# Block 1's running maxima spread over the partitions by DMA instead of by products on TensorE

## The chip, the cores and the metric

The kernel runs on one core of a Trainium2 chip. Five engines work side by side: TensorE (PE, with its weight loads PEld), VectorE (DVE), ScalarE (ACT), GpSimd (POOL) and SyncE (SP, which here only issues DMAs). The metric is the device time of one execution in microseconds, the median of several runs. Below, "layer 0" and "layer 1" are the two layers of block 1.

## The reference, cut to what matters

Two blocks of two layers each work on 256 tokens of width 1024, all in float32. Block 1's layer projects the normalised input with `w_in` into mLSTM inputs (q, k, v, output gate, two gates), and into q, k, v of a dilated attention. Block 2 has a gated mixer and ends in a mixture of eight experts. The change touches the mLSTM of block 1 alone:

```python
b = jnp.cumsum(lf, axis=-1)
dmat = jnp.where(lower, b[..., :, None] - b[..., None, :] + li[..., None, :], NEG_INF)
m_t = jnp.maximum(a, jnp.max(dmat, axis=-1))
s = jnp.einsum("bhnqd,bhnkd->bhnqk", q, k) * jnp.exp(dmat - m_t[..., None])
...
h = num / jnp.maximum(jnp.abs(den), jnp.exp(-m_t))[..., None]
```

The kernel does not go chunk by chunk. For each of 4 heads and 2 directions it forms the whole matrix of decay weights, exp(ga[s] - gmax[t]), over 256 tokens. `ga` is the input gate less the cumulated forget gate, and `gmax` its running maximum. Tokens that may not be seen get a weight of 0, by a mask of 2^100 that is added to `gmax` inside the exponent.

## The kernel before

Weights come from memory in units of 128x2048 floats (four slabs of 128x512), by DMAs that SP issues. Each unit is split into a high part `w_hi` (ACT, L729) and a low part `w_lo` (DVE, L1128). A slab step on PE is six matmuls of 128x512 (L2150 to L2152, three for each half of the tokens). A chunk of W_in is eight slab steps over `kt` = 0 to 7, and there are seven chunks, `c` = 0 to 6. The program of each engine is written out by hand, in order, and the engines meet at semaphores. Small work of block 1 is set between slab steps by `inside_w_in(c, kt)` (L2447).

What happens around the change, in each layer:

- DVE's `mlstm_gates` (L1356) makes `gcum`, `ga`, `gmax` and `gm` as rows on 4 partitions (one for each head), with 2 directions x 256 tokens each. It also splits `gmax` into `gmax_hi` and `gmax_lo` (L1372, L1373). It raises `ag_made`.
- Pool's `rotary` (L592) turns q and k of the attention (`aqk` to `art`), in two halves of six operations, and raises `rotated`; then Pool clears `kz` (L640). In layer 0 it then clears a table in device memory by 32 DMAs, one after the other (L646).
- In chunk 4, PE runs `decays` (L2349), which turns `ga` and `gm` into columns. Then it runs turns (L2224) of `qk` at kt 1 and of `art` at kt 2 and kt 4, and `logits(0)` at kt 6. Last before each slab step it runs `weights(kt)` (L2360): six matmuls that spread row `h` of `gmax` over 128 partitions in a PSUM bank and add the mask, 256 + 128 columns.
- ACT's `decay_weights(n)` (L821) takes the exponential of that bank into `wexp[n]`, n = 0 to 7.
- In chunks 5 and 6 the eight attention heads follow each other, one for every two slab steps. PE turns the exponentials (`turn_p`, L2405) and forms the next `logits`; DVE multiplies by the counts (`turned`, L1672, into `pts`) and takes the next maximum (`peak`, L1662); ACT takes the exponential (`head_exp`, L840); PE forms the output (`attend`, L2417). Between these steps DVE makes the taps of the convolution (L1647, L1649), low parts and evictions (L1633).
- `scores(h)` on PE and `decayed(h)` on DVE (L1700), from the end of chunk 6 on, use `wexp`.

Of the kernel before, what the change touches and what calls it, by code (L numbers as in the profile page):

```python
# [234 lines left out]
def masks():  # L235
# [14 lines left out]
    "pool_step": (3, 0, 0, 0, 0, 0),  # L250
    "rotated": (1, 0, 0, 0, 0, 0),
# [19 lines left out]
    "dve_step": (48, 114, 0, 0, 0, 8),  # L271
# [35 lines left out]
    "w_full": (8, 0, 0, 0, 0, 0),  # L307
# [19 lines left out]
def program(nc, t, debug=()):  # L327

    with ExitStack() as ctx:
# [54 lines left out]
        table = nc.dram_tensor("table", (2 * NE * P, D), F32).ap()  # L384

# [32 lines left out]
        gmax_hi, gmax_lo = (at(f"gmax_{n}", y_at + 2 * S * i, [MH, 2, S], F32R) for i, n in enumerate(("hi", "lo")))  # L418
# [62 lines left out]
        head_r = masks_r[0:MH, 6 * P:(6 + MH) * P]  # L481
# [95 lines left out]
        def _(pool):  # L577
# [14 lines left out]
            def rotary():  # L592

                for tt in range(TT):
                    src = aqk[:, tt, :].rearrange("p (h two c) -> p h two c", two=2, c=32)
# [18 lines left out]
            for layer in range(DEPTH):  # L614
# [22 lines left out]
                rotary()  # L637

                pool.wait_ge(*me.at(s.rotated, 1))
                pool.memset(kz[:, :, :], 0.0).then_inc(*me.up(s.kz_zero))  # L640
                if layer == 0:
# [72 lines left out]
        def _(act):  # L714
# [106 lines left out]
            def decay_weights(n):  # L821

                h, d = divmod(n, 2)
                act.wait_ge(*me.next(s.w_full))
                for region, (lo, hi) in enumerate(((0, 256), (256, 384))):
                    st = region if d == 0 else 1 - region
                    o = 64 + d * 8 + st * 4 + h
                    op = act.activation(wexp[n][:, lo:hi], bank[6 + n % 2][:, lo:hi], ACT.Exp, scale=-1.0,
                                        bias=small[:, o:o + 1])
                op.then_inc(*me.up(s.w_exp))  # L830
# [17 lines left out]
            for layer in range(DEPTH):  # L848
# [57 lines left out]
                for n in range(4):  # L906
                    decay_weights(n)
                high(12)
                for n in range(4, 7):
                    decay_weights(n)  # L910
                head_exp(0)
                decay_weights(7)
# [4 lines left out]
                head_exp(1)  # L917
                high(14)
                head_exp(2)
                head_exp(3)  # L920
# [3 lines left out]

                head_exp(5)
                act.wait_ge(*me.next(s.conv_made))
                act.activation(conv[:, :, :], conv[:, :, :], ACT.Silu).then_inc(*me.up(s.silu_made))
                head_exp(6)
                high(16)
# [186 lines left out]
        def _(dve):  # L1116
# [239 lines left out]
            def mlstm_gates():  # L1356
# [15 lines left out]
                link(dve.tensor_copy(gmax_hi[:, :, :], gmax[:, :, :]))  # L1372
                dve.tensor_tensor(gmax_lo[:, :, :], gmax[:, :, :], gmax_hi[:, :, :].bitcast(F32), ALU.subtract)  # L1373
# [223 lines left out]
            for layer in range(DEPTH):  # L1597
# [187 lines left out]
                taps(1, 1)  # L1785
                normalise(0, 3).then_inc(*me.up(s.normed))
# [346 lines left out]
        def _(pe):  # L2133
# [226 lines left out]
            def weights(n):  # L2360

                h, d = divmod(n, 2)
                b = bank[6 + n % 2]
                if n == 1:
                    pe.wait_ge(*me.next(s.am_made))
                if n >= 2:
                    pe.wait_ge(*me.at(s.w_exp, n - 1))
                sel = head_r[:, h * P:(h + 1) * P]
                mask = late[:, d * P:(d + 1) * P]


                pe.matmul(b[:, 0:S], sel, gmax_hi[:, d, :], start=True, stop=False)
                pe.matmul(b[:, 0:S], sel, gmax_lo[:, d, :], start=False, stop=False)
                o = d * P
                pe.matmul(b[:, o:o + P], ident_r, mask, start=False, stop=True)
                q0 = P * (1 - d)
                pe.matmul(b[:, S:S + P], sel, gmax_hi[:, d, q0:q0 + P], start=True, stop=False)
                pe.matmul(b[:, S:S + P], sel, gmax_lo[:, d, q0:q0 + P], start=False, stop=False)
                pe.matmul(b[:, S:S + P], ident_r, mask, start=False, stop=True).then_inc(*me.up(s.w_full))

# [538 lines left out]
```

## Time and profile before

| | us |
|---|---|
| median of 3 runs | 2090.98 (2087.89 to 2093.93) |
| the profiled execution | 2083.31 |
| its span | 2081.5 |

The times come from the runs of the kernel alone. The profile is of one execution, so a time worked out from rows is set against 2083.31 first. The columns of the timeline are: start in us from the start of the span, length in us, engine, line, operation, output<-inputs, shapes, count, and in brackets the idle time before it with what ended it. Matmuls are pipelined: two that start 0.23 us apart are shown as 0.39 us long, so their starts tell the pace.

### The profile page before, as it was taken

The page shows a single profiled execution, that of the slowest core. Times are in us where ns is not written, and L with a number is a line of the kernel's source. Part 1 is how long each engine was busy: PE and PEld are TensorE (multiplying, and loading weights), DVE is VectorE, ACT ScalarE, POOL GpSimd, SP SyncE. Part 2 cuts the span into 40 slices and gives each one's busy share as a digit, 9 for nine tenths or more (in the row PEclk, how much of TensorE's full clock was granted, in tenths as well). Part 3 has the DMA queues.
Part 4 walks back from the last instruction along what each step waited for, and adds up shares of the span by engine and source line. Part 5 has one row for each costly group of instructions (what it writes and reads, how often), then busy time and mean ns, then how long its engine had stood idle before and what let it go on. Part 6 is the DMA issues. An engine that isn't in the chain of part 4 may idle for free.

```text
span 2081.5 us, 24041 instructions
## 1 busy us (share of the span) xinstructions
PE 2035.6 (98%) x9640; PEld 1678.1 (81%) x9640; DVE 1576.3 (76%) x1553; ACT 1199.8 (58%) x1075; POOL 126.5 (6%) x134
## 2 busy tenths in 40 slices
PE   8999999999999999999999999999999999999996
PEld 6888888888888787887877878888787888878885
DVE  6687654787655676446779888888888988888897
ACT  5455443454544454434537767777777767777774
POOL 1511000500000101000001000000000000000100
PEclk9999999999999999999999999999999999999998
DMA  6446455424555445554449989898999989899994
GB/s 251 148 171 230 175 189 182 142 102 142 191 184 199 159 160 206 190 186 169 162 142 370 381 352 398 336 416 334 417 369 363 393 341 415 333 417 374 398 402 178
DMA packets 82211, 554.97 MB, mean 267 GB/s; under 512 B 9504, under 2 KB 9664, under 8 KB 18480
## 3 DMA queue, kind: packets, MB, share of 16 engines
q1 hardware_dynamic: 73952, 525.43, 66.2%
q0 software_dynamic: 8144, 27.95, 3.6%
q8 instruction: 79, 1.29, 0.2%
q14 instruction: 36, 0.29, 0.0%
HBM read 538.14 MB, written 15.20 MB: 266 GB/s over the span
## 4 chain that ended last, share of the span: by engine, by line
PE 86%; DVE 7%; DMA 4%; ACT 2%; issue 1%; SPq 0%; DVEq 0%; ACTq 0%
PE bank L2150 13%; PE bank L2152 13%; PE bank L2151 13%; PE bank L2753 13%; PE bank L2755 13%; PE bank L2754 13%; DMA raw<-in_weights 4%; DVE w_lo L1128 3%; PE bank L2224 2%; PE bank L2248 2%; ACT w_hi L729 1%; PE bank L2417 1%; PE bank L2389 1%; DVE x_lo L1166 1%; PE bank L2634 0%
## 5 line engine op out<-in xcount | busy, mean ns | idle before, releaser
L1128 DVE TENSOR_TENSOR w_lo<-raw,w_hi 128x2048 fp32r<-128x2048 f32 x497 | 1122.3, 2294 | 223.1 <-ACT w_hi L729 222.6
L729 ACT ACTIVATE w_hi<-raw 128x2048 fp32r<-128x2048 f32 x497 | 926.9, 1912 | 149.9 <-PE bank L2152 85.1
L2150 PE MATMUL bank<-w_hi,x_hi 128*128 128x512 f32 x944 | 376.6, 399 | 8.6 <-DVE x_lo L1261 3.8
L2152 PE MATMUL bank<-w_lo,x_hi 128*128 128x512 f32 x944 | 368.7, 391 | 0.0
L2151 PE MATMUL bank<-w_hi,x_lo 128*128 128x512 f32 x944 | 367.8, 390 | 0.0
L2753 PE MATMUL bank<-w_hi,xe_hi 128*128 128x512 f32 x896 | 354.1, 395 | 9.7 <-DVE w_lo L1128 9.7
L2755 PE MATMUL bank<-w_lo,xe_hi 128*128 128x512 f32 x896 | 349.5, 390 | 0.0
L2754 PE MATMUL bank<-w_hi,xe_lo 128*128 128x512 f32 x896 | 349.0, 389 | 0.0
L2150 PEld LDWEIGHTS bank<-w_hi,x_hi 128*128 128x128 f32 x944 | 177.4, 188 | 46.2 <-issue 7.4
L2152 PEld LDWEIGHTS bank<-w_lo,x_hi 128*128 128x128 f32 x944 | 177.2, 188 | 38.1
L2753 PEld LDWEIGHTS bank<-w_hi,xe_hi 128*128 128x128 f32 x896 | 168.3, 188 | 48.5 <-issue 9.1
L2151 PEld LDWEIGHTS bank<-w_hi,x_lo 128*128 128x128 f32 x944 | 177.6, 188 | 33.6
L2755 PEld LDWEIGHTS bank<-w_lo,xe_hi 128*128 128x128 f32 x896 | 168.2, 188 | 35.8
L2754 PEld LDWEIGHTS bank<-w_hi,xe_lo 128*128 128x128 f32 x896 | 168.4, 188 | 33.3
L2753 PE MATMUL bank<-w_hi,he_hi 128*128 128x512 f32 x448 | 177.4, 396 | 0.0
L2755 PE MATMUL bank<-w_lo,he_hi 128*128 128x512 f32 x448 | 174.8, 390 | 0.0
L2754 PE MATMUL bank<-w_hi,he_lo 128*128 128x512 f32 x448 | 174.5, 390 | 0.0
L2150 PE MATMUL bank<-w_hi,h_hi 128*128 128x512 f32 x344 | 134.7, 392 | 1.1 <-DVE w_lo L1128 1.1
L2152 PE MATMUL bank<-w_lo,h_hi 128*128 128x512 f32 x344 | 134.0, 389 | 0.0
L2151 PE MATMUL bank<-w_hi,h_lo 128*128 128x512 f32 x344 | 133.9, 389 | 0.0
L2755 PEld LDWEIGHTS bank<-w_lo,he_hi 128*128 128x128 f32 x448 | 84.1, 188 | 17.9
L815 ACT ACTIVATE he_hi<-bank 128x512 fp32r<-128x512 f32 x56 | 33.5, 599 | 111.4 <-PE bank L2248 111.4
(361 smaller groups left out, 1788.9 us busy)
## 6 DMA issues: line engine op xcount, KB each, us to landing
raw<-in_weights SPq DMA_DIRECT2D x497, 1024.0 KB, 6.4
table<-ws_t POOLq DMA_DIRECT2D x32, 256.0 KB, 2.8
rows_in<-table POOLq DMA_DIRECT2D x7, 512.0 KB, 12.5
table<-rows_out POOLq DMA_DIRECT2D x7, 512.0 KB, 9.3
raw<-in_weights SPq DMA_DIRECT2D x8, 256.0 KB, 6.8
x<-in_x SPq DMA_DIRECT2D x2, 512.0 KB, 6.6
gb<-in_ln_mix_g POOLq DMA_DIRECT2D x2, 512.0 KB, 4.0
gb<-in_ln_mix_b POOLq DMA_DIRECT2D x2, 512.0 KB, 6.2
```

The source lines that it names most:

```text
L729: act.activation(w_hi[splits.slot(body, step, k)][:, :], raw[slot][:, :], ACT.Copy).then_inc(*me.up(s.hi_made))
L815: act.activation(dest, bank[4 + tbanks.slot(me.body, me.step, me.group)][:, :], ACT.Copy).then_inc(*me.up(s.t_hi))
L1128: dve.tensor_tensor(w_lo[slot][:, :], raw[slot][:, :], w_hi[high][:, :].bitcast(F32), ALU.subtract)\
L1166: op = dve.scalar_tensor_tensor(out=lo[:, k, :], in0=b[:, j * S:(j + 1) * S], scalar=src[:, o:o + 1], in1=hi[:, k, :].bitcast(F32), op0=AL ...
L2150: pe.matmul(out, hi[:, place, rows], w_hi[high][:, cols], start=first, stop=False)
L2151: pe.matmul(out, lo[:, place, rows], w_hi[high][:, cols], start=False, stop=False)
L2152: mm = pe.matmul(out, hi[:, place, rows], w_lo[low][:, cols], start=False, stop=last)
L2224: op = pe.transpose(bank[4 + slot][:, o:o + P], src(2 * i + j, tt), ident)
L2248: op = pe.transpose(b[:, j * P:(j + 1) * P], src(j), ident)
L2753: pe.matmul(out, hi[:, kt // 4, rows], w_hi[high][:, cols], start=kt == 0, stop=False)
L2754: pe.matmul(out, lo[:, kt // 4, rows], w_hi[high][:, cols], start=False, stop=False)
L2755: mm = pe.matmul(out, hi[:, kt // 4, rows], w_lo[low][:, cols], start=False, stop=kt == kts - 1)
```

## The change

The running maxima no longer go through PE. Pool waits for `ag_made` and stores `gmax` (4 x 512 floats) into a buffer `peaks` in device memory. After the first half of `rotary` it reads them back by two DMAs that give every partition two heads' rows, into `gmax_rows`, which lies on the buffer `y`. After the second half and the clearing of `kz`, Pool adds the mask with 16 additions of 128x128. For every `n` one writes the third block of `wexp[n]` and one changes `gmax_rows` in place. ACT's `decay_weights` reads these, and the eight calls stand at other places in ACT's order. DVE drops the two operations that made `gmax_hi` and `gmax_lo`, and waits for four of the exponentials before it writes its first outputs into `y`. PE drops `weights`.

```diff
-        gmax_hi, gmax_lo = (at(f"gmax_{n}", y_at + 2 * S * i, [MH, 2, S], F32R) for i, n in enumerate(("hi", "lo")))
+        gmax_rows = at("gmax_rows", y_at, [P, 2, 2, 512])
+        head_rows = [gmax_rows[:, h % 2, 1 - h // 2, :] for h in range(MH)]
...
-            def rotary():
+            def rotary(between):
 
                 for tt in range(TT):
+                    if tt:
+                        between()
...
-                rotary()
+                pool.wait_ge(*me.at(s.ag_made, 1))
+                pool.dma_start(peaks[:, :], gmax[:, :, :].rearrange("p a b -> p (a b)")).then_inc(*me.up(s.peaks_stored, 16))
+
+                def spread_peaks():
+
+                    pool.wait_ge(*me.at(s.peaks_stored, 16))
+                    for half in range(2):
+                        pool.dma_start(gmax_rows[:, :, 1 - half, :], peaks[2 * half:2 * half + 2, :].partition_broadcast(P))\
+                            .then_inc(*me.up(s.peaks_spread, 16))
+
+                rotary(spread_peaks)
 
                 pool.wait_ge(*me.at(s.rotated, 1))
                 pool.memset(kz[:, :, :], 0.0).then_inc(*me.up(s.kz_zero))
+                pool.wait_ge(*me.at(s.peaks_spread, 32))
+                pool.wait_ge(s.masks_made.sem, 1)
+                for n in range(2 * MH):
+                    h, d = divmod(n, 2)
+                    mask = late[:, d * P:(d + 1) * P].bitcast(F32)
+                    own, other = (slice(d * S + i * P, d * S + (i + 1) * P) for i in (d, 1 - d))
+                    pool.tensor_tensor(wexp[n][:, S:S + P], head_rows[h][:, other], mask, ALU.add)
+                    op = pool.tensor_tensor(head_rows[h][:, own], head_rows[h][:, own], mask, ALU.add)
+                op.then_inc(*me.up(s.late_added))
...
-                act.wait_ge(*me.next(s.w_full))
+                if n == 0:
+                    act.wait_ge(*me.next(s.late_added))
...
+                    src = head_rows[h][:, d * S:(d + 1) * S] if region == 0 else wexp[n][:, lo:hi]
+                    op = act.activation(wexp[n][:, lo:hi], src, ACT.Exp, scale=-1.0, bias=small[:, o:o + 1])
...
-                link(dve.tensor_copy(gmax_hi[:, :, :], gmax[:, :, :]))
-                dve.tensor_tensor(gmax_lo[:, :, :], gmax[:, :, :], gmax_hi[:, :, :].bitcast(F32), ALU.subtract)
...
+                dve.wait_ge(*me.at(s.w_exp, 4))
                 normalise(0, 3).then_inc(*me.up(s.normed))
...
-                if c == 4:
-                    weights(kt)
```

ACT's calls, before: 0 to 3 after `high(11)`, 4 to 6 after `high(12)`, 7 after `head_exp(0)`. Now: 0 and 1 after `head_exp(1)`, 2 and 3 after `head_exp(2)`, 4 and 5 before `head_exp(5)`, 6 and 7 before `high(16)`.

PE in chunk 4 of layer 0, around the first turn of `art`, before:

```order
L2224 MATMUL bank<-const,art 128x128 x8
L2372 MATMUL bank<-gmax_hi,masks_r 128x256
L2373 MATMUL bank<-gmax_lo,masks_r 128x256
L2375 MATMUL bank<-masks_r 128x128
L2377 MATMUL bank<-gmax_hi,masks_r 128x128
L2378 MATMUL bank<-gmax_lo,masks_r 128x128
L2379 MATMUL bank<-masks_r 128x128
L2150 MATMUL bank<-w_hi_54,x_hi 128x512
```

and now (L2251 is the turn, L2177 to L2179 the slab step):

```order
L2251 MATMUL bank<-const,art 128x128 x8
L2177 MATMUL bank<-w_hi_54,x_hi 128x512
L2178 MATMUL bank<-w_hi_54,x_lo 128x512
L2179 MATMUL bank<-w_lo_179,x_hi 128x512
L2177 MATMUL bank<-w_hi_54,x_hi 128x512
```

The six products are gone, and the slab step follows the turn directly. ACT in layer 0, from the seventh exponential of decay weights to the second `head_exp`, before (L828 is `decay_weights`, L840 `head_exp`, L729 a high part):

```order
L828 ACTIVATE wexp_121<-bank,small 128x256
L828 ACTIVATE wexp_121<-bank,small 128x128
L840 ACTIVATE pa<-bank,small 128x256 x2
L828 ACTIVATE wexp_122<-bank,small 128x256
L828 ACTIVATE wexp_122<-bank,small 128x128
L883 ACTIVATE av<-bank,small 128x8x64
L729 ACTIVATE w_hi_54<-raw_172 128x2048
L840 ACTIVATE pa<-bank,small 128x256 x2
```

and now, from the first `head_exp` to the third (L854 is `decay_weights`, L865 `head_exp`, L753 a high part):

```order
L865 ACTIVATE pa<-bank,small 128x256 x2
L908 ACTIVATE av<-bank,small 128x8x64
L753 ACTIVATE w_hi_54<-raw_171 128x2048
L865 ACTIVATE pa<-bank,small 128x256 x2
L854 ACTIVATE wexp_114<-gmax_rows,small 128x256
L854 ACTIVATE wexp_114<-wexp_114,small 128x128
L854 ACTIVATE wexp_115<-gmax_rows,small 128x256
L854 ACTIVATE wexp_115<-wexp_115,small 128x128
L753 ACTIVATE w_hi_55<-raw_172 128x2048
L865 ACTIVATE pa<-bank,small 128x256 x2
```

The calls stand behind the second `head_exp` now, ahead of the high part and of the third. Pool in layer 0, from the end of the first rotary half, now (before, no DMA stood between the halves, and the clearing of `ws_t` followed that of `kz`):

```order
L611 TENSOR_TENSOR art<-art,kz 128x16x32
L649 DMA gmax_rows<-peaks 128x2x512 x2
L606 TENSOR_TENSOR art<-aqk,const 128x16x32
L607 TENSOR_TENSOR art<-aqk,const 128x16x32
L608 TENSOR_TENSOR kz<-aqk,const 128x512
L609 TENSOR_TENSOR kz<-aqk,const 128x512
L610 TENSOR_TENSOR art<-art,kz 128x16x32
L611 TENSOR_TENSOR art<-art,kz 128x16x32
L655 MEMSET kz 128x2048
L662 TENSOR_TENSOR wexp_114<-gmax_rows,masks_r 128x128
L663 TENSOR_TENSOR gmax_rows<-gmax_rows,masks_r 128x128
```

The last two rows come eight times. What moved is that two DMA issues stand ahead of the second rotary half, and sixteen additions behind the clearing of `kz`.

## Rows read from the trace of the kernel before

**Rows 1.** The page: busy us of each engine, share, instructions.

```profile
PE 2035.6 (98%) x9640; PEld 1678.1 (81%) x9640; DVE 1576.3 (76%) x1553; ACT 1199.8 (58%) x1075; POOL 126.5 (6%) x134
```

**Rows 2.** Windows, layer 0: stretch, length, busy us by engine, clock, DMA.

```profile
65.00:92.50 27.50, 27.50 (x144) 21.28 (x144) 16.59 (x30) 12.26 (x23) 13.12 (x13) 1.00 0.35 133
92.50:122.50 30.00, 30.00 (x176) 25.85 (x174) 28.32 (x55) 15.39 (x19) 4.51 (x9) 1.00 0.50 177
```

**Rows 3.** Timeline of PE, end of chunk 3 and start of chunk 4.

```profile
61.43 1.03 PE L2224 MATMUL bank<-const,qk 128*128 128x128 f32 x8
62.22 0.48 PE L2150 MATMUL bank<-w_hi,x_hi 128*128 128x512 f32 x1
...
65.14 1.05 PE L2356 MATMUL bank<-const,ga 4*128 4x4 f32 x8
...
66.95 0.36 PE L2372 MATMUL bank<-gmax_hi,masks_r 4*128 4x256 f32 x1
```

**Rows 4.** Timeline of PE around one call of `weights`.

```profile
76.57 0.39 PE L2152 MATMUL bank<-w_lo,x_hi 128*128 128x512 f32 x1
76.89 0.38 PE L2372 MATMUL bank<-gmax_hi,masks_r 4*128 4x256 f32 x1
...
78.38 0.40 PE L2151 MATMUL bank<-w_hi,x_lo 128*128 128x512 f32 x1
```

**Rows 5.** Timeline of PE: turn of `art`, logits, `turn_p`, `attend` of head 3.

```profile
73.19 1.03 PE L2224 MATMUL bank<-const,art 128*128 128x128 f32 x8
...
85.86 0.59 PE L2389 MATMUL bank<-kz,aq_t 128*128 128x256 f32 x2
...
87.05 0.38 PE L2372 MATMUL bank<-gmax_hi,masks_r 4*128 4x256 f32 x1
...
92.46 0.60 PE L2405 MATMUL bank<-const,pa 128*128 128x128 f32 x4
...
110.99 1.00 PE L2417 MATMUL bank<-av,pts 128*128 128x65 f32 x8
```

**Rows 6.** Timeline of Pool: end of the rotation and clearing of `kz`.

```profile
68.22 3.20 POOL L605 TENSOR_TENSOR art<-art,kz 128x512 f32<-128x512 f32 x1
71.38 1.27 POOL L606 TENSOR_TENSOR art<-art,kz 128x512 f32<-128x512 f32 x1
72.71 1.80 POOL L640 MEMSET kz<- 128x2048 f32 x1
```

**Rows 7.** Timeline of DVE, layer 0.

```profile
45.20 0.68 DVE L1373 TENSOR_TENSOR gmax_lo<-gmax,gmax_hi 4x512 fp32r<-4x512 f32 x1
...
67.77 2.52 DVE L1128 TENSOR_TENSOR w_lo<-raw,w_hi 128x2048 fp32r<-128x2048 f32 x1 [1.77 <-ACT w_hi L729]
...
80.26 3.48 DVE L1766 COPY kz<-bank 64x256 f32<-64x256 f32 x8 [4.02 <-PE bank L2224]
83.78 1.67 DVE L1649 SCALAR_TENSOR_TENSOR conv<-ct,pc,conv 128x256 f32<-128x256 f32 x4
87.23 0.69 DVE L1662 TENSOR_REDUCE small<-bank 128x2 f32<-128x512 f32 x1 [1.78 <-PE bank L2391]
...
92.73 0.75 DVE L1633 TENSOR_SCALAR av<-bank,small 128x512 f32<-128x512 f32 x1 [0.83 <-PE bank L2152]
...
110.14 0.68 DVE L1672 TENSOR_TENSOR pts<-bank,const 128x512 f32<-128x512 f32 x1
```

**Rows 8.** Timeline of ACT: `decay_weights`, a high part, the third `head_exp`.

```profile
71.96 0.73 ACT L828 ACTIVATE wexp<-bank,small 128x256 f32<-128x256 f32 x2 [0.70 <-PE bank L2379]
...
95.85 1.92 ACT L729 ACTIVATE w_hi<-raw 128x2048 fp32r<-128x2048 f32 x1
100.67 0.84 ACT L840 ACTIVATE pa<-bank,small 128x256 f32<-128x256 f32 x2 [2.91 <-DVE small L1664]
```

**Rows 9.** Pool's broadcasts: group by line (busy, mean ns); the page's landing times.

```profile
L587 POOL DMA_DIRECT2D gb<-in_ln_mix_g x2 | 1.1, 557 | 144.9 <-PE bank L2224 144.9
...
gb<-in_ln_mix_b POOLq DMA_DIRECT2D x2, 512.0 KB, 6.2
```

More of the change, by code:

```diff
@@ L250 @@
     "pool_step": (3, 0, 0, 0, 0, 0),
+    "peaks_stored": (16, 0, 0, 0, 0, 0),
+    "peaks_spread": (32, 0, 0, 0, 0, 0),
+    "late_added": (1, 0, 0, 0, 0, 0),
     "rotated": (1, 0, 0, 0, 0, 0),
@@ L270 @@
     "gw_low": (1, 2, 0, 0, 0, 0),
-    "dve_step": (48, 114, 0, 0, 0, 8),
+    "dve_step": (47, 114, 0, 0, 0, 8),
     "rs_in": (3, 12, 0, 0, 0, 1),
@@ L306 @@
     "am_full": (1, 0, 0, 0, 0, 0),
-    "w_full": (8, 0, 0, 0, 0, 0),
     "st_full": (4, 0, 0, 0, 0, 0),
@@ L384, in program @@
         table = nc.dram_tensor("table", (2 * NE * P, D), F32).ap()
+        peaks = nc.dram_tensor("peaks", (MH, 2 * S), F32).ap()
         pad(APART)
@@ L480, in program @@
         ident_r, far, late = masks_r[:, 0:P], masks_r[:, P:4 * P], masks_r[:, 4 * P:6 * P]
-        head_r = masks_r[0:MH, 6 * P:(6 + MH) * P]
         def sem(name):
@@ L827, in decay_weights @@
                     o = 64 + d * 8 + st * 4 + h
-                    op = act.activation(wexp[n][:, lo:hi], bank[6 + n % 2][:, lo:hi], ACT.Exp, scale=-1.0,
-                                        bias=small[:, o:o + 1])
+                    src = head_rows[h][:, d * S:(d + 1) * S] if region == 0 else wexp[n][:, lo:hi]
+                    op = act.activation(wexp[n][:, lo:hi], src, ACT.Exp, scale=-1.0, bias=small[:, o:o + 1])
                 op.then_inc(*me.up(s.w_exp))
@@ L905, in _ @@
                 act.activation(small[:, 96:112], small[:, 80:96], ACT.Exp, scale=-1.0).then_inc(*me.up(s.em_made))
-                for n in range(4):
-                    decay_weights(n)
                 high(12)
-                for n in range(4, 7):
-                    decay_weights(n)
                 head_exp(0)
-                decay_weights(7)
                 act.wait_ge(*me.at(s.pads, 1))
@@ L917, in _ @@
                 head_exp(1)
+                decay_weights(0)
+                decay_weights(1)
                 high(14)
                 head_exp(2)
+                decay_weights(2)
+                decay_weights(3)
                 head_exp(3)
@@ L923, in _ @@
                 evict(v[:, 0, :, 0:MD], MH)
+                decay_weights(4)
+                decay_weights(5)
                 head_exp(5)
@@ L928, in _ @@
                 head_exp(6)
+                decay_weights(6)
+                decay_weights(7)
                 high(16)
@@ L2358, in decays @@
                 op.then_inc(*me.up(s.am_full))
[L2360 to L2379, printed above, removed]
             def logits(h):
@@ L2397, in turn_p @@
                 pe.wait_ge(*me.at(s.att_exp, h + 1))
-                if h == 0:
-                    pe.wait_ge(*me.at(s.w_exp, 2 * MH))
-                else:
+                if h:
                     pe.wait_ge(*me.at(s.pts_made, h))
```

## Prediction, made before the changed kernel had run

> **What bounds the kernel now.** I read the busy table first. PE counts as busy for 98% of the span, DVE for 76%, ACT for 58%, POOL for 6% [rows 1]. A busy PE says little, since its matmuls overlap; so I looked at the stretches of block 1 by windows. The edit sits in the fifth chunk of W_in and touches the two chunks after it. In the fifth chunk (65 to 92.5 us) PE is busy throughout, and DVE for 16.6 of 27.5 us. In the next stretch (92.5 to 122.5 us) PE is busy throughout again, but DVE now for 28.3 of 30 us [rows 2]. The reader is to see two engines there, PE that never rests and DVE close behind it. The second layer has the same picture some 337.4 us later, so I work everything out in the first layer and double it.
>
> To see how close, follow one hand-over. The DVE product that makes `pts` of head 3 starts at 110.14 and takes 0.68, so it ends at 110.82; PE uses it at 110.99 [rows 5, 7]. The slack is 0.17 us. PE's order is the bound up to about 92 us, and from there PE and DVE are bounds together. The table of waits names nobody that PE waits for between 60 and 145 us, which fits: each thing arrives just in time.
>
> **What PE loses.** `weights(n)` is six small matmuls, eight times a layer. The last matmul of one slab step starts at 76.57, the first of the six at 76.89, and the second matmul of the next slab step at 78.38 [rows 4]. From 76.57 to 78.38 are 1.81 us; without the six these would be two ordinary starts, 2 x 0.24 = 0.5 (1.46 us of a slab step over its six matmuls, below). So one call costs 1.3 us of PE. Checked over the whole chunk: from 66.95 (the first such matmul) to 92.46 (the first of `turn_p`) are 25.5 us [rows 3, 5]. Without the calls there would be eight slab steps of 1.46 (two of them fill 62.22 to 65.14), three turns of 0.79 (61.43 to 62.22) [rows 3] and the logits of 1.2 us (85.86 to 87.05) [rows 5], together 15.2. So PE would have 10.3 us less, if nothing else held it; 8 x 1.3 gives 10.6. I take 10.6 us a layer as the most that PE can win.
>
> **What holds PE in chunk 4.** I walk the new order with the durations of before. The 16 gate transposes run from 65.14 to 66.95 [rows 3]. Then a slab step (to 68.4), the turn of `qk` (69.2), a slab step (70.7). Now PE wants `art`, for which Pool must have finished the rotation. Before, Pool's last rotary operation ended at 71.38 + 1.27 = 72.65, and PE began that turn at 73.19 [rows 5, 6], half a microsecond later; nobody waited. Pool's part is not shorter now. It gets one small DMA issue ahead of the rotation and two in the middle. An issue from Pool with a broadcast source takes about 0.56 us [rows 9], so the second half starts 1.1 to 1.7 us later. Against that, its first half starts 1.1 us sooner, since DVE drops two operations in front of the last `aqk` eviction (the one shown takes 0.68) [rows 7]. Moreover the fifth operation of that half takes 3.20 us and the same one after it 1.27 [rows 6]: it ran against DVE's low part that starts at 67.77 [rows 7], and that one stays where it is. So I leave the end of the rotation at 72.65, with 71.6 and 74.0 as bounds (the lower one because PE's turn also needs the `ct` copies behind that low part).
>
> The Trainium skill, page "SBUF — State Buffer", section "Who interferes with whom", says that a DVE instruction with two SBUF inputs and a GpSimd instruction that reads SBUF hold one shared port in turn, each for its whole length. The trace agrees by [rows 6]: 3.20 us against 1.27 for one operation. By that rule alone, with DVE always busy on two SBUF inputs, the sum would be the one of the second rival below; by the row of 1.27 it is the one that I form.
>
> So PE waits 2 us, turns `art` at 72.7 to 73.5, does two slab steps (76.4), turns the rest (77.2). DVE copies `kz` from 77.2, where it was 80.26, for 3.48 us, to 80.7 [rows 7]. PE does two more slab steps to 80.1, waits 0.6 for `kz`, and has the logits of head 0 from 80.7, where it was 85.86 [rows 5]. Two slab steps later the chunk ends at 81.9 + 2.9 = 84.8 instead of 92.46: PE is 7.6 us ahead.
>
> **What DVE allows after that.** DVE has nothing removed here, so it only wins what it waited for. `kz` starts 3.1 us sooner. Ahead of the first `peak` (87.23) it waited 1.78 us for the logits [rows 7]; now its taps end at 82.4, and the logits are there. That peak is 4.8 us sooner. The eviction of `av` waited 0.83 us for PE [rows 7]; PE is 7.6 us ahead by then, so the wait goes: 5.6. A few waits of 0.15 to 0.35 us follow in the heads after it, 0.7 in all: at most 6.3. At head 3 the slack was 0.17, so there PE falls back to DVE's pace and has 5.6 to 6.3 us left of its 7.6. I take **6.0 us a layer**. After that both run in the old order with the old distances, and the gain stays.
>
> **What ACT and Pool add.** Eight `decay_weights` of 0.73 us move from chunk 4 into the gaps of the head loop [rows 8]. They now read SBUF; I leave the duration. Ahead of the third `head_exp` ACT idled 2.91 us [rows 8]; two of the calls fill 1.5 of it. The later pairs lie in gaps of 3 us as well, so they cost nothing. If that cover went, each pair would cost 1.5 us. Pool's new sixteen additions of 128x128 have no row of their own. A 128x512 one takes 1.27 us free and 3.20 against DVE [rows 6]; a quarter of 1.27 is 0.32, and with a fixed part of some 0.1 I estimate 0.4, for it is nearest to the free row. They start when `kz` is cleared (72.71 + 1.80 = 74.5 [rows 6]) and end at 74.5 + 6.4 = 81. The spread itself, 1 MB in two transfers, is issued before 65; a broadcast of 512 KB took 6.2 us to land [rows 9], so it lands by 72, before it is wanted. ACT needs the result at about 90.4, after its second `head_exp`. The table clears that follow on Pool in layer 0 start 6.5 us later; nobody waits for them in block 1.
>
> On DVE's side the additions can cost something, for they may hold back the four taps at 80.7 (1.67 us [rows 7]). The bounds are nothing and sixteen turns of 0.35, 5.6 us. As they are mostly done by 80.7 I take 0, inside the 5.6 to 6.3 above.
>
> **The sum.** 2 x 6.0 = 12.0 us. The profiled execution took 2083.3 us (span 2081.5); that makes 2071.3. The median of the runs is 2091.0, 0.37% above it, and the same 12 us give **2079.0**. About 0.3% (6.3 us) is what a measurement of this kernel can tell from no change.
>
> **The rivals.**
> - *PE keeps all.* If DVE were not the bound, PE would win 10.6 a layer, 21 in all: 2083.3 - 21 = 2062 profiled, 2070 in the median. For it speaks PE's 30 of 30 us; against it the slack of 0.17 us at head 3, and Pool's rotation. Chance 0.10.
> - *Pool and DVE share it away.* Each of the sixteen additions stops DVE once for 0.35 us: 5.6 of the 6.0 go, 0.4 a layer remains, 2090 in the median. The same follows if the rotation ends at 78 instead of 72.65, for PE's turn of `art` moves with it. For it: 3.20 against 1.27 in [rows 6] shows that the two disturb each other. Against it: DVE idles or copies from PSUM while most additions run, and the rotary operation of 1.27 us at 71.38 ran beside exactly such copies. Chance 0.20.
> - *Slower: the masks come late.* ACT's queue holds `decay_weights(0)` ahead of `high(14)` and the third `head_exp`, which is wanted at 100.67 - 6 = 94.7. With 1.46 for the two calls and 1.9 for the high part behind them, the masks must be there by 91.3. That is (91.3 - 74.5) / 16 = 1.05 us an addition; above it ACT, then PE and DVE stop. At 1.05 + 6/16 = 1.4 us the gain is used up. At 2 us an addition a layer loses 15.2 - 6 = 9 us, and the median becomes 2109; at 3.20 us (all as in the contended row) it loses 28 a layer, 2147. Against it: DVE would have to hold the port nearly always. Chance 0.08.
> - The change does what it says: the order on PE has 96 rows fewer, 2 x 8 x 6. No chance is given to the opposite.
>
> **Chances.** Forecast (a gain of 8 to 16 us) 0.62, full gain 0.10, most given back 0.20, slower 0.08. Of the forecast nearly all is faster by over 0.3%; of the third case a small part is. So faster 0.70, same 0.22, slower 0.08. The range goes from the full gain with the spread of the runs shown (2070 - 3 = 2067) to the case in which all is given back (2092). What it leaves out is the slower case and the edges.
>
> **What would show it.** PE should have an idle time of about 2 us ahead of the first turn of `art`, and one of about 0.6 ahead of the first logits. `turn_p` of head 0 should start near 84.8, the first `peak` near 82.4, `attend` of head 3 near 105. DVE should have almost no idle time from its first `peak` to the low part of unit 14. Pool's sixteen additions should take 6 to 7 us and be over by 82. I am wrong if the rotation ends after 74, if DVE's taps at 81 take much over 1.7 us, if ACT waits for Pool, or if a later stage eats a gain that is there at 137 us.

## The result, and the profile after

The changed kernel takes 2068.3 us (median of four runs, 2068.09 to 2069.4), against 2089.4 us for the kernel before beside it (four runs, 2086.57 to 2093.93). The ratio is 0.9898, with a 95% interval of 0.9881 to 0.9914. That is 21.1 us, where 12.0 were forecast: the sign and the range held, the size did not. The profiled execution took 2068.47 us (span 2066.7) against 2083.31 (span 2081.5), so the two profiles differ by 14.8 us only. There are two gaps to explain, then: 12.0 to 14.8, and 14.8 to 21.1.

Busy time by engine, from the page, answers to [rows 1]:

```profile
PE 2019.7 (98%) x9544; PEld 1666.1 (81%) x9544; DVE 1577.9 (76%) x1549; ACT 1200.5 (58%) x1075; POOL 139.6 (7%) x172
```

PE lost 96 instructions and 15.9 us, Pool gained 38 and 13.1 us. The same two stretches of layer 0 as in [rows 2] (length; busy us of PE, PEld, DVE, ACT, POOL with counts; clock; DMA share; GB/s):

```profile
65.00:92.50 27.50, 25.06 (x139) 20.39 (x137) 22.50 (x36) 11.53 (x16) 19.11 (x26) 1.00 0.48 167
92.50:122.50 30.00, 30.00 (x173) 25.59 (x172) 27.82 (x62) 19.62 (x32) 4.87 (x9) 1.00 0.50 176
```

DVE went from 16.59 to 22.50 us in the first one, because the heads start there now; PE rests for 2.4 us. Where it rests, the timeline of PE shows; in it `decays` starts at 66.55, 1.41 us later than in [rows 3], so distances are counted from there:

```profile
66.55 1.05 PE L2383 MATMUL bank<-const,ga 4*128 4x4 f32 x8
...
73.21 1.09 PE L2251 MATMUL bank<-const,art 128*128 128x128 f32 x8 [0.87 <-POOL art L611]
...
81.19 0.70 PE L2395 MATMUL bank<-kz,aq_t 128*128 128x256 f32 x2 [0.49 <-DVE kz L1792]
...
85.11 0.62 PE L2409 MATMUL bank<-const,pa 128*128 128x128 f32 x4
...
89.30 1.11 PE L2421 MATMUL bank<-av,pts 128*128 128x65 f32 x8 [1.08 <-DVE pts L1698]
...
105.12 1.00 PE L2421 MATMUL bank<-av,pts 128*128 128x65 f32 x8
```

PE waits for `art` (0.87), for `kz` (0.49), and a third time for the first `pts` (1.08). `attend` of head 3 comes 38.57 us after `decays`, and came 45.85 us after it [rows 3, 5]: 7.28 us sooner. The first `turn_p` comes 18.56 us after it instead of 27.32, so PE was 8.8 us ahead before it waited for the first `pts`. That is layer 0. In layer 1 of this profile the clock is at half for 3.4 us ahead of `art`; PE does not wait for `art` there, and waits 0.84 for `kz` and 0.75 for the first `pts`. The timeline of DVE, against [rows 7]:

```profile
75.18 1.83 DVE L1673 TENSOR_SCALAR conv<-ct,pc 128x256 f32<-128x256 f32 x4
77.64 3.49 DVE L1792 COPY kz<-bank 64x256 f32<-64x256 f32 x8 [0.64 <-PE bank L2251]
81.16 2.00 DVE L1675 SCALAR_TENSOR_TENSOR conv<-ct,pc,conv 128x256 f32<-128x256 f32 x4
83.19 0.69 DVE L1688 TENSOR_REDUCE small<-bank 128x2 f32<-128x512 f32 x1
...
88.57 0.68 DVE L1698 TENSOR_TENSOR pts<-bank,const 128x512 f32<-128x512 f32 x1
...
104.26 0.68 DVE L1698 TENSOR_TENSOR pts<-bank,const 128x512 f32<-128x512 f32 x1
```

Counted from `decays`, DVE starts the `kz` copies 4.0 us sooner than before, the first `peak` 5.5, the `pts` of head 3 7.3. The four taps before the `peak` took 2.00 instead of 1.67. In the kernel before, DVE and PE had these two for head 0:

```profile
93.40 0.68 DVE L1672 TENSOR_TENSOR pts<-bank,const 128x512 f32<-128x512 f32 x1
```

```profile
95.39 1.00 PE L2417 MATMUL bank<-av,pts 128*128 128x65 f32 x8
```

So PE took `pts` of head 0 up 1.3 us after DVE had made it, where at head 3 it was 0.17; and DVE starts it 6.2 us sooner now. Pool, against [rows 6]:

```profile
56.90 1.30 POOL L610 TENSOR_TENSOR art<-art,kz 128x512 f32<-128x512 f32 x1
...
61.80 1.54 POOL L649 DMA_DIRECT2D gmax_rows<-peaks  x2 [0.30 <-POOL art L611]
63.36 1.44 POOL L606 TENSOR_TENSOR art<-aqk,const 128x512 f32<-128x512 f32 x1
...
68.59 1.28 POOL L610 TENSOR_TENSOR art<-art,kz 128x512 f32<-128x512 f32 x1
69.83 3.32 POOL L611 TENSOR_TENSOR art<-art,kz 128x512 f32<-128x512 f32 x1
...
74.98 0.46 POOL L662 TENSOR_TENSOR wexp<-gmax_rows,masks_r 128x128 f32<-128x128 f32 x1
...
81.45 0.64 POOL L663 TENSOR_TENSOR gmax_rows<-gmax_rows,masks_r 128x128 f32<-128x128 f32 x1
```

The sixteen additions take 0.45 to 0.51 us each, the last one 0.64, and end at 82.1. In the second half of the rotation it is now the last operation that shares its time with DVE's low part (3.32), no longer the fifth. In the first half the fifth operation took 3.22 before and takes 1.30 now. ACT, against [rows 8]:

```profile
90.81 0.51 ACT L854 ACTIVATE wexp<-gmax_rows,small 128x256 f32<-128x256 f32 x1
...
95.39 0.84 ACT L865 ACTIVATE pa<-bank,small 128x256 f32<-128x256 f32 x2 [1.28 <-DVE small L1690]
```

The first pair of `decay_weights` runs 8.7 us after the additions have ended, and the `head_exp` behind it still finds 1.28 us of idle time. The spread lands in 5.9 us (page; 6.2 in [rows 9]):

```profile
gmax_rows<-peaks POOLq DMA_DIRECT2D x4, 512.0 KB, 5.9
```

### The profile page after: what moved, and what is told of

Read it like the earlier page. It is cut to its first block, busy times and chain, and to the rows that moved or that the text cites. A ratio compares the mean times of both kernels' runs of the same rounds, so it can differ in the third digit from the quotient of the medians.

```text
span 2066.7 us, 23887 instructions
## 1 busy us (share of the span) xinstructions
PE 2019.7 (98%) x9544; PEld 1666.1 (81%) x9544; DVE 1577.9 (76%) x1549; ACT 1200.5 (58%) x1075; POOL 139.6 (7%) x172
## 3 DMA queue, kind: packets, MB, share of 16 engines
q8 instruction: 78, 1.28, 0.2%
## 4 chain that ended last, share of the span: by engine, by line
PE 83%; DVE 9%; DMA 4%; ACT 2%; POOL 1%; issue 1%; SPq 0%; DVEq 0%; POOLq 0%; ACTq 0%
PE bank L2755 13%; PE bank L2757 13%; PE bank L2756 13%; PE bank L2177 12%; PE bank L2179 12%; PE bank L2178 12%; DMA raw<-in_weights 4%; DVE w_lo L1156 3%; PE bank L2251 2%; PE bank L2275 2%; ACT w_hi L753 1%; PE bank L2421 1%; DVE x_lo L1194 1%; PE bank L2395 1%; PE bank L2636 0%
## 5 line engine op out<-in xcount | busy, mean ns | idle before, releaser
L753 ACT ACTIVATE w_hi<-raw 128x2048 fp32r<-128x2048 f32 x497 | 927.5, 1912 | 147.6 <-PE bank L2179 85.0
L2177 PE MATMUL bank<-w_hi,x_hi 128*128 128x512 f32 x944 | 377.5, 400 | 9.7 <-DVE w_lo L1634 4.3
L2179 PE MATMUL bank<-w_lo,x_hi 128*128 128x512 f32 x944 | 369.5, 391 | 0.0
L2177 PEld LDWEIGHTS bank<-w_hi,x_hi 128*128 128x128 f32 x944 | 177.8, 188 | 47.8 <-issue 8.5
L2179 PEld LDWEIGHTS bank<-w_lo,x_hi 128*128 128x128 f32 x944 | 177.8, 188 | 38.4
L2177 PE MATMUL bank<-w_hi,h_hi 128*128 128x512 f32 x344 | 134.7, 392 | 1.1 <-DVE w_lo L1156 1.1
L2179 PE MATMUL bank<-w_lo,h_hi 128*128 128x512 f32 x344 | 133.9, 389 | 0.0
L2757 PEld LDWEIGHTS bank<-w_lo,he_hi 128*128 128x128 f32 x448 | 84.1, 188 | 17.9
```

The lines of the kernel that those rows point to most:

```text
L753: act.activation(w_hi[splits.slot(body, step, k)][:, :], raw[slot][:, :], ACT.Copy).then_inc(*me.up(s.hi_made))
L2177: pe.matmul(out, hi[:, place, rows], w_hi[high][:, cols], start=first, stop=False)
L2179: mm = pe.matmul(out, hi[:, place, rows], w_lo[low][:, cols], start=False, stop=last)
L2757: mm = pe.matmul(out, hi[:, kt // 4, rows], w_lo[low][:, cols], start=False, stop=kt == kts - 1)
```

## The experiments

Below, "the interval" is the time from `decays` to the start of PE's product of `v` and `wexp`, 71.6 us in both layers of the profile before, and 64.3 and 64.8 in that after.

**The kernel before, unchanged**, for the spread of its times.

> The kernel before, unchanged. The profiled execution of before took 2083.3 us, while its other executions took 2086.6 to 2093.9; after took 2068.1 to 2069.4 in all four. Theory A (the edit is worth some 14.6 us, which is what the two traces differ by, and the other 6 us are executions of before that ran slower for a reason that is not the edit): ratio 0.998 to 1.002, and the times of before spread over several us, or lie near 2083 on this chip. Theory B (before is truly at 2090, the trace of before was a lucky one): this trace shows a span of about 2088 and the extra 5 us in one place.

2086.9 us (12 runs, 2084.1 to 2102.7), ratio 1.0004 (0.9988 to 1.0021). The spread of 18.7 us goes with TensorE's mean granted clock: 2084.07 us at 0.997, 2088.33 at 0.994, 2094.53 at 0.991, 2102.72 at 0.986. The profile that the forecast used shows 0.997 and 2083.31; no other execution of this kernel was as fast.

**Products back on PE.** The changed kernel, with six products of the old shapes at the eight old places. They write into a bank that nobody reads.

```diff
+            def spare_products(n):
+                b = bank[6]
...
+                pe.matmul(b[:, 0:S], sel, rows, start=True, stop=False)
+                pe.matmul(b[:, 0:S], sel, rows, start=False, stop=False)
+                pe.matmul(b[:, o:o + P], ident_r, mask, start=False, stop=True)
+                pe.matmul(b[:, S:S + P], sel, rows[:, 0:P], start=True, stop=False)
+                pe.matmul(b[:, S:S + P], sel, rows[:, 0:P], start=False, stop=False)
+                pe.matmul(b[:, S:S + P], ident_r, mask, start=False, stop=True)
...
+                if c == 4:
+                    spare_products(kt)
```

> The kernel after, with six products of the removed kind and size put back on PE at each of the eight places in chunk 4, into a bank that nobody reads. Theory (PE's time in chunk 4 is what was won, cut to DVE's pace): the whole gain goes, ratio to before 0.999 to 1.001, mixing starts about 7 us later in a layer than in after. Rival (the gain comes from the two DVE operations that went, or from the exponentials that left chunk 4): the ratio stays near 0.990.

2088.0 us (12 runs), ratio 0.9995 (0.9978 to 1.0012). The intervals are 71.66 us in both layers, those of before. Everything else of the change is still in, so DMAs, additions, moved exponentials and DVE's two dropped operations are worth nothing that shows without PE's time. What they are worth beside it is another question, and the next run asks it of the exponentials.

**ACT's exponentials at their old places.**

```diff
+                for n in range(4):
+                    decay_weights(n)
                 high(12)
+                for n in range(4, 7):
+                    decay_weights(n)
                 head_exp(0)
+                decay_weights(7)
...
                 head_exp(1)
-                decay_weights(0)
-                decay_weights(1)
                 high(14)
```

> The kernel after, with ACT's eight decay_weights at their old places (0 to 3 ahead of high(12), 4 to 6 ahead of the first head_exp, 7 behind it). Theory (Pool's masks are ready at 82 us, and ACT would stand still for them): four exponentials, the high part and three more follow from 82, so the first head_exp comes at about 89.9 instead of 84.1 and PE waits for it some 4.8 us: 7.3 - 4.8 = 2.5 us a layer remain, ratio to before about 0.997. Rival (ACT's order does not matter, for ACT has room): ratio near 0.990.

2078.0 us, ratio 0.9953 (0.994 to 0.9966); intervals of 68.96 and 68.81, so 2.6 and 2.8 us of a layer's gain remain. The timelines of PE, and of ACT:

```profile
89.26 1.06 PE L2406 MATMUL bank<-const,pa 128*128 128x128 f32 x4 [3.81 <-ACT pa L865]
```

```profile
81.64 0.51 ACT L854 ACTIVATE wexp<-gmax_rows,small 128x256 f32<-128x256 f32 x1 [9.58 <-POOL gmax_rows L663]
...
88.30 0.82 ACT L865 ACTIVATE pa<-bank,small 128x256 f32<-128x256 f32 x2
```

ACT holds its queue until the additions end, and the first `head_exp` comes at 88.3 instead of 84.1; PE waits 3.81 us for it. The move of the calls is worth more than half of what the intervals gain. The kernel with the products back has the calls moved too and gains nothing, so it is worth that only once PE is relieved. (This profile has two stretches at half clock in each layer, where the changed kernel has at most one. The second begins at 89.3 us, at the end of PE's wait of 3.81, so a part of the longer intervals is the clock's.)

**DVE relieved.** First taps of both halves, and the second halves of the `av` and `v` evictions, on ACT instead of DVE.

```diff
+                for blk in range(8):
+                    w = pc1[:, PC1["conv"] + blk * CW:PC1["conv"] + blk * CW + 1]
+                    op = act.activation(conv[:, blk, :], ct[:, blk, 0:S], ACT.Copy, scale=w)
+                op.then_inc(*me.up(s.first_taps))
...
-                evict(av[:, 0, :, 0:AD], AH)
+                evict_both(av, AH, AD)
...
-                taps(0, 0)
```

> The kernel after, with less on DVE: the first tap of both halves of the convolution (two times four operations) and the second halves of the evictions of av and v are made by ACT. Theory (DVE sets the pace from its first peak to the sixth head): 1.14 + 2 x 0.75 = 2.6 us a layer leave that stretch, of which 2.0 to 2.6 are won, 4 to 5 us in all against after, ratio to before 0.987 to 0.988. Rival (PE is the bound there, as its busy share of 100% says): no gain, 0.990.

2069.8 us, ratio 0.9911 (0.9897 to 0.9925), so no faster than the change as it is, and a miss of the expectation. Intervals of 63.49 and 63.37: 0.8 and 1.45 us shorter, where 2.0 to 2.6 were expected. Some 0.3 of the 1.45 is the clock's, since the changed kernel's profile has a stretch at half clock in layer 1 and this one has none. PE still waits 0.88 for `art` and 0.46 for `kz` ahead of the part that was relieved. Its wait for the first `pts` fell from 1.08 to 0.44, and behind it PE waits for nobody up to 120 us, so from there PE was the bound as well, as the rival says. 0.8 us are still there at 2050 us. Then the last 20 us take more than that back. DVE in the tail, in this kernel and in the changed one:

```profile
2056.53 1.29 DVE L1256 BATCH_NORM_STATS2 small<-acc 128x6 f32<-128x512 f32 x2 [3.79 <-issue]
```

```profile
2055.09 1.29 DVE L1244 BATCH_NORM_STATS2 small<-acc 128x6 f32<-128x512 f32 x2 [1.53 <-issue]
```

The same instruction, untouched by the edit, waits 3.79 us instead of 1.53 for nothing that the profile shows. All the other profiles of this case, the kernel before included, have 1.53 or 1.54. What makes it wait was not settled.

**The changed kernel again, and products of 128 rows.** The second is the kernel with products back on PE, but each of the four products that had operands of 4 rows has them on all 128, same columns.

```diff
-                sel = masks_r[0:MH, (6 + h) * P:(7 + h) * P]
+                sel = masks_r[:, (6 + h) * P:(7 + h) * P]
...
-                rows = masks_r[0:MH, 6 * P:8 * P]
+                rows = masks_r[:, 4 * P:6 * P]
```

> The kernel after, unchanged. It took 2068.1 to 2069.4 us in four executions, the kernel before 2084.7 to 2102.7 in 23, and in those the time follows TensorE's mean granted clock (2084 to 2085 at 0.996 to 0.997, 2089 to 2090 at 0.993, 2094.5 at 0.991, 2102.7 at 0.987). Theory C (the edit is worth 14.6 us by its own steps, and the rest of the 21 comes from stretches at the lower clock that before has more often): ratio 0.989 to 0.991, a spread under 2 us, and a mean clock that hardly varies. Rival (four executions were too few): a spread of 5 us or more.

> pe_back (whose 12 executions spread from 2084.7 to 2092.6, clock 0.991 to 0.996) with one edit: the four products whose operands have 4 rows get operands of 128 rows, with the same columns. The PE time of the products stays. Theory C (it is the products on four rows in chunk 4 that bring the lower clock): the spread shrinks to under 2 us at a clock of 0.996 or more, and the median falls from 2088 to 2084 or 2085, ratio to before about 0.9985. Rival (PE's small matmuls as such, or chance, bring it): same spread and median as pe_back.

The changed kernel again: 2069.6 us (2068.3 to 2070.7), ratio 0.9909 (0.9893 to 0.9926), clock 0.995 in each of six runs; a spread of 2.3 us, slightly more than expected. With products of 128 rows: 2076.8 us (2074.5 to 2079.3), ratio 0.9943 (0.9925 to 0.996). It was meant for the spread alone, with the same PE time as its sister, and is 11 us faster than that: a miss. Its intervals are 68.11 and 68.08, 3.6 us shorter than its sister's, though it has a stretch at half clock in both layers and its sister's profile has none. The timelines of PE around one call, 4 rows and then 128:

```profile
78.48 0.38 PE L2394 MATMUL bank<-masks_r 4*128 4x256 f32 x1
78.70 0.28 PE L2395 MATMUL bank<-masks_r 4*128 4x256 f32 x1
78.91 0.33 PE L2397 MATMUL bank<-masks_r 128*128 128x128 f32 x1
79.16 0.32 PE L2398 MATMUL bank<-masks_r 4*128 4x128 f32 x1
79.33 0.27 PE L2399 MATMUL bank<-masks_r 4*128 4x128 f32 x1
79.52 0.33 PE L2400 MATMUL bank<-masks_r 128*128 128x128 f32 x1
79.69 0.44 PE L2177 MATMUL bank<-w_hi,x_hi 128*128 128x512 f32 x1
```

```profile
78.38 0.28 PE L2394 MATMUL bank<-masks_r 128*128 128x256 f32 x1
78.50 0.28 PE L2395 MATMUL bank<-masks_r 128*128 128x256 f32 x1
78.62 0.22 PE L2397 MATMUL bank<-masks_r 128*128 128x128 f32 x1
78.68 0.27 PE L2398 MATMUL bank<-masks_r 128*128 128x128 f32 x1
78.79 0.28 PE L2399 MATMUL bank<-masks_r 128*128 128x128 f32 x1
78.90 0.28 PE L2400 MATMUL bank<-masks_r 128*128 128x128 f32 x1
79.01 0.44 PE L2177 MATMUL bank<-w_hi,x_hi 128*128 128x512 f32 x1
```

Six products take 1.21 us from first start to the next slab step in the one form, and 0.63 in the other. As a test of the spread this run is void, since two things changed at once.

**Late masks.** Forty-eight more additions on Pool ahead of the sixteen.

```diff
+                for _ in range(3):
+                    for n in range(2 * MH):
...
+                        pool.tensor_tensor(ln_gb[:, 0, 0:P], head_rows[h][:, other], mask, ALU.add)
+                        link(pool.tensor_tensor(ln_gb[:, 0, P:2 * P], head_rows[h][:, own], mask, ALU.add))
```

> The kernel after, with 48 more additions of the same size on Pool ahead of the 16, into a place that nobody reads, in pairs that wait for each other. Theory (masks late): 24 pairs of some 1.1 us and the 16 of 0.43 end at 75 + 26 + 7 = 108 us at the earliest, ACT stands at decay_weights(0) from 90.8, has 1.3 us to spare, and a layer gets 16 us longer, more if the additions run against DVE's low parts: 32 to 50 us in all against after, ratio to before 1.006 to 1.015. Rival (ACT and DVE have cover of several us in each head): under 10 us a layer.

2108.5 us, ratio 1.0094 (1.0071 to 1.0117), 39 us over the changed kernel; intervals of 84.0 and 84.7, 19.7 and 19.9 us longer, where 16 or more were expected. The timeline of ACT, and of PE:

```profile
111.26 0.51 ACT L861 ACTIVATE wexp<-gmax_rows,small 128x256 f32<-128x256 f32 x1 [18.93 <-POOL gmax_rows L670]
```

```profile
115.33 1.11 PE L2416 MATMUL bank<-const,pa 128*128 128x128 f32 x4 [15.27 <-ACT pa L872]
```

The chain is the one of the slower rival: additions, `decay_weights(0)`, the third `head_exp`, PE. PE's product behind the third `head_exp` comes 18.1 us later, counted from `decays`, than in the changed kernel. The clock is part of the rest: it stands at half from 102 us, while PE waits, to 119 us, some 4 us after PE works again. In the changed kernel the chain has a margin: the masks are there 8.7 us before ACT wants them.

**The three DMAs issued by ACT instead of Pool.**

```diff
-                rotary(spread_peaks)
+                rotary()
...
+                act.wait_ge(*me.next(s.ag_made))
+                act.dma_start(peaks[:, :], gmax[:, :, :].rearrange("p a b -> p (a b)")).then_inc(*me.up(s.peaks_stored, 16))
```

> The kernel after, with the three DMAs issued by ACT in its idle times (the store before the third eviction, the spread before the fourth) instead of by Pool. Pool's rotation then ends 2.2 us sooner, or up to 4, if its last operation gets ahead of DVE's low part. PE waited 0.87 us for the rotation, 0.49 for kz and 1.08 for the first pts in after. Theory (the rotation, then DVE, limit what PE keeps): 1 to 1.5 us a layer are won against after, 2 to 3 in all, ratio to after 0.9986 to 0.999. Rival (PE is held by something else): same as after within 0.5 us.

2069.9 us, ratio 0.9915 (0.9898 to 0.9933): the same time as the changed kernel, and a miss of the expectation. The timeline of Pool:

```profile
62.11 3.22 POOL L604 TENSOR_TENSOR art<-aqk,const 128x512 f32<-128x512 f32 x1
...
70.38 3.33 POOL L609 TENSOR_TENSOR art<-art,kz 128x512 f32<-128x512 f32 x1
```

Counted from `decays` (67.07 here), the second half does start 1.8 us sooner, and its first operation then takes 3.22 us instead of 1.44, beside a low part of DVE. From `decays` to the end of the rotation there are 6.6 us in both kernels, and PE waits 0.90 for `art`. The rotation's end went by DVE's low parts here; the issues of the DMAs were in their shadow.

**More profiles, to see where the clock falls.** Two of the kernel before, one of the changed kernel.

> The kernel before, unchanged, profiled again, to see where its granted clock falls. What is known: its first profile shows no stretch below full clock but the last 20 us (mean 0.997, 2083.31 us), its second one shows three more (the first 20 us, 60 to 80 us, 1600 to 1620 us, each at 0.91 over its 20 us; 2086 us), and its median over 11 to 23 executions lies at 2087.5 to 2089.4. Theory A (the gap between the profiled 2083.3 and the median is made of such stretches, each 1.8 us of lost clock, and the time pays each in full): this profile lies at 2083.3 us plus 1.8 us for each stretch below full clock beyond the last 20 us, so with 2 to 4 of them at 2087 to 2091. Theory B (the gap comes from something else, such as late transfers): the profile reads 2087 or more with no more than one such stretch.

> A third look at the kernel before. As for the one ahead of it: Theory A gives 2083.3 us plus 1.8 us for each stretch below full clock, wherever these lie; Theory B a time that does not go by their number. Where they lie is open: if the products on four rows bring them, they stand in block 1 at 60 to 80 or 400 to 420 us; if not, they stand as often in block 2, where both kernels do the same work.

> The changed kernel, profiled a third time. Its two profiles so far show stretches below full clock at the same places (0 to 20, 60 to 80 or 380 to 420, 400 to 420 us), and its time stays within 2068.1 to 2070.7 us. Theory A' (in the changed kernel TensorE waits for art, kz and pts in chunk 4, so a stretch of low clock ahead of these waits shortens them and is not paid): 2068 to 2071 us with one to three such stretches in block 1, and the interval from chunk 4's decays to mix within 64.2 to 64.9 us with or without one. Theory B' (it is steady because its clock does not fall): no stretch in block 1.

The kernel before took 2088.72 us (`before_p2`, clock 0.994) and 2085.84 (0.996), the changed one 2071.73 (0.995), 1 us above the bound that its expectation gives for the executions so far. Windows of the second of the two of before (`before_p3`), then of the changed kernel again (`ctl_after`):

```profile
68.00:70.00 2.00, 2.00 (x9) 1.63 (x10) 1.22 (x1) 1.98 (x2) 1.92 (x2) 0.75 0.97 397
70.00:72.00 2.00, 2.00 (x6) 1.41 (x6) 1.43 (x2) 0.58 (x4) 2.00 (x1) 0.50 0.11 45
72.00:74.00 2.00, 2.00 (x14) 1.62 (x12) 1.20 (x2) 0.30 (x2) 1.94 (x3) 0.90 0.00 0
```

```profile
68.00:70.00 2.00, 2.00 (x8) 1.61 (x9) 1.10 (x1) 1.98 (x2) 1.92 (x3) 0.69 1.03 371
70.00:72.00 2.00, 2.00 (x11) 1.80 (x9) 2.00 (x3) 0.28 (x2) 2.00 (x1) 0.50 0.36 147
72.00:74.00 2.00, 2.00 (x13) 1.69 (x12) 1.06 (x2) 1.92 (x2) 1.94 (x2) 0.96 0.02 8
```

The clock stands at half, 1.2 instead of 2.4 GHz, over parts of these windows (0.50 in the middle one), which add up to 1.7 us of lost clock. Such stretches begin 2 to 4 us after `decays`. Of the four profiles of before, one has no such stretch in block 1, two have one in layer 0, and one has it in both layers. Of the three of the changed kernel all have one in layer 1, and one has it in layer 0 too. What a stretch costs differs, though:

| interval, us | without a stretch | with one |
|---|---|---|
| before | 71.57, 71.57, 71.58, 71.58 | 73.16, 73.22, 73.16, 73.18 |
| after, layer 0 | 64.29, 64.36 | 64.51 |
| after, layer 1 | none seen | 64.82, 64.82, 64.82 |

Before, PE had no slack and paid 1.6 us each time. Now it pays 0.2 in layer 0, because the waits behind it shrink: in the profile with a stretch there PE does not wait for `art` at all, and 0.81 instead of 1.08 for the first `pts` (0.49 for `kz` as before). For layer 1 the kernel with the DMAs on ACT gives a measure, which has no stretch and 64.52: 0.3. So Theory A' held for the intervals, and B' did not. Theory A held in block 1; in block 2, 1.6 us stand behind the one stretch seen in the middle of a profile of before (1600 to 1620 us).

A third place is the start. The first 20 us have a mean clock of 1.00 in the profile that the forecast used, 0.91 in two of the others of before, and 0.83 in `before_p2`; these reach `decays` at 65.1, 65.8, 66.2 and 66.8 us. The three profiles of the changed kernel have 0.91 there.

## Why the prediction was right and wrong

- *What bounds the kernel, what PE loses.* Right. Putting the six products back takes the whole gain (0.9995). In layer 0 PE came 7.3 us sooner and rested 2.4 us more, 9.7 together, against 10.3 to 10.6 forecast as the most.
- *Rotation.* I left its end at 72.65, 7.5 us after `decays`. It came 6.6 us after it, so PE waited 0.87 us for `art`, not 2. **This is the first term that was off.** The issues cost 1.8 us between the halves, a little over the 1.1 to 1.7 that I gave them. The first operation of the rotation ended 1.1 us sooner, as forecast. What I had not counted is the fifth operation of the first half, which no longer met a low part (1.30 instead of 3.22). So the second half started 1.2 us sooner, and only its last operation, not its last two, came behind DVE's low part. The kernel with the DMAs on ACT has the same end of the rotation, so moving the issues away gains nothing there. The Trainium skill, page "SBUF — State Buffer", section "Who interferes with whom", has a GpSimd instruction that reads SBUF and a DVE instruction with two SBUF inputs exclude each other; 1.44 against 3.22 us for one operation, by its place beside a low part, agrees.
- *What DVE allows.* The mechanism was right in the main, the size was off. First `peak` 5.5 us sooner, forecast 4.8: 0.9 more from the rotation, 0.3 less for slower taps. `pts` of head 3 7.3 us sooner, forecast at most 6.3. The small waits after `av` gave 1.05 us, where I had 0.7 and then took the middle. **So the step "I take 6.0 us a layer" failed**: 7.3 and 6.75 were measured, 14.0 together instead of 12.0, and the second had a stretch at half clock in it. The meeting place was off too: I let PE fall back to DVE's pace at head 3, by its slack of 0.17. It met DVE at head 0, where it was 8.8 us ahead, waited 1.08 for the first `pts`, and for nobody behind that up to head 3. Taking more work off DVE gave 0.8 us, so from there on PE is a bound as near as DVE.
- *ACT and Pool add nothing.* Right for ACT, and the test with the old places shows what this cover was worth: 4 to 4.7 us a layer, a part of it by the clock. Pool's additions took 0.43 us from start to start (0.4 estimated), ended at 82.1 (81 to 82), and DVE's four taps ahead of the `peak`, beside the last of them, took 0.3 us more, not 0.
- *The sum of the profiles.* Of the 14.8 us between them 14.0 are the two intervals. The profile of before reached `decays` 1.4 us earlier than this one of after, and had no time at half clock ahead of it, which this one has. Against that, the part behind 1090 us (1080 after) was 2.5 us shorter. That part takes 989.2 to 991.0 us in the four profiles of before, 986.9, 986.9 and 989.9 in the three of after. The 991.0 and the 989.9 are profiles with a stretch at half clock in it, at 1600 and at 1825 us. With the products back it is 989, as before, and with the DMAs on ACT 987, as after. So some 2 us go with the change there, and why stays open.
- *The median.* **This is the step that failed most**: "the median of the runs is 2091.0, 0.37% above it, and the same 12 us give 2079.0". I took the 7.7 us between profile and median for a constant of the measurement. It goes with time at half clock, and the profile was an execution with none of it outside its last microseconds: at a mean clock of 0.994, that of many executions, the kernel before takes 2087 to 2090 us. The changed kernel has 0.995 in all its eleven runs and a median equal to its profile. So the same addition that held before did not hold after. Where the time goes, `before_p2` shows: it took 5.4 us more than the profile that the forecast used, and 1.7 of them lie ahead of `decays`, with its mean clock of 0.83 there, and 1.6 in each of the two intervals, each with one stretch. The changed kernel's profile has its stretches at the start and in layer 1 already, and one in layer 0 would add 0.2.
- *What stays open.* Whether the median execution of before has its stretches where `before_p2` has them is not shown. Executions of before at 2094 to 2103 us have far more time at half clock than any of its profiles, so their stretches have no place. The kernel with the products back has the wide spread again (2084.7 to 2092.6), which ties it to the products or to the lack of slack on PE, and does not say to which.
- *The rivals.* That PE keeps all gave 2070, nearest to the measured 2068.3, and that is luck: PE did not keep 10.6 us a layer but 7.3. Sharing it away did not happen: the first taps took 1.83 us beside the additions (1.13 before), which the wait for `kz` behind them hid, and the four before the `peak` lost 0.3. Late masks are real as a mechanism and need some 9 us more on Pool.

## What to carry to other kernels

Before a gain worked out from one profile is taken off a median, compare the mean clock of that execution with the clocks of the runs; where they differ, part of the distance is time at half clock, which here the kernel with slack on PE mostly hid and the one without it paid. Work taken off a bound engine must be looked for again at each later hand-over: here PE won 9.7 us a layer, kept 7.3, and kept 2.7 where ACT's queue stayed as it was. An instruction that is issued earlier on an engine sharing a port may only meet another partner, so look at what runs beside it at its new time.

## What was not expected of the hardware

- A stretch of some 3.4 us at half clock comes 2 to 4 us behind `decays` in both kernels, in one layer at least of 9 of the 13 profiles of this case, although in layer 0 PE counts as busy without a break from 40 us on. What PE did just ahead was the sixteen 4x4 transposes and a slab step or a part of it. Whether these bring it was not tried. The changed kernel, which has no `weights`, has it too, so the products of `weights` are not needed for it.
- Products on 4 rows set among ones on 128 rows start 0.17 to 0.25 us apart, with 128 rows throughout 0.06 to 0.12 us. Six of them cost 1.21 against 0.63 us. The Trainium skill, page "TensorE: Matmul & The Clock Gate", section "Why this matters for your kernels", has a single product on 32 rows take as long as one on 128. Carried over to 4 rows, that rule would have made both forms equal, and the measurement decides otherwise here. Whether the 4 rows or the alternation of the two forms costs it was not separated. With these dummy operands it is 11 us, so the kernel before could perhaps have had half of the 21 us by this alone; it was not tried on it.
- A DVE instruction 12 us before the end waits 1.53 or 1.54 us for nothing shown in twelve profiles and 3.79 us in one, that of the kernel with DVE relieved in block 1. Whether the edit or the one execution brings it is not shown.
